# A two-layer diffusion backbone on one core: row form of the first modulation product, half-wise loads and LayerNorm, clock fillers, and router work between pw2's tiles

## The chip, the core and the metric

The kernel runs on one core of a Trainium2 chip. The core has TensorE for matmuls (PE; PEld is its weight load), VectorE (DVE), ScalarE (ACT), GpSimd (POOL) and SyncE (SP), which here only issues DMAs. Each engine works through its own queue in order and waits on semaphores. The metric is the device time of one execution in microseconds (us); lower is better. All data are float32.

## What is computed

The reference, cut to what matters (256 latent tokens `x`, 256 context tokens `ctx`, width 1024, 16 experts, two experts for each token):

```
for i in range(2):
    sh1, sc1, g1, sh2, sc2, g2 = split(silu(c) @ w_mod[i] + b_mod[i], 6)      # also for c_ctx
    h = rmsnorm(x, norm1_g[i]) * (1 + sc1) + sh1
    if i == 1: y = windowed_sink_gqa(h, hc, w_qkv, w_o, sink, rope)           # attention
    else:      # Conformer convolution, for x and for ctx
        a, gate = split(h @ w_pw1 + b_pw1, 2)
        u = depthwise_conv31(a * sigmoid(gate), w_dw) + b_dw
        y = silu(layernorm(u, ln_g, ln_b)) @ w_pw2 + b_pw2
    x = x + g1 * y                                                             # ctx likewise in layer 0
    h2 = rmsnorm(x, norm2_g[i]) * (1 + sc2) + sh2
    s = sigmoid(h2 @ router_w)      # best of 4 groups, then its top 2 experts, weights normed
    x = x + g2 * sum over the two experts of w * ((silu(h2 @ w_gate) * (h2 @ w_up)) @ w_down)
return rmsnorm(x, final_g)
```

## The kernel before

The order of all work is written out by hand: one block of code for each engine, with semaphores between them. No scheduler moves anything.

*Start.* SP loads the four tiles of 128 tokens (L326), then the first third of the modulation weights in eight pieces `k` of 1 MB (L328), then the weights of the first projection pw1 in four quarters, for each its `a` half and its gate half (L331). ACT squares the tokens, DVE scales them, PE transposes them (L781). PE multiplies pieces 0 to 6 of the modulation weights with the conditioning vector in row form (L790): the vector is the stationary operand, the weights stream, and four results stand side by side in one bank. DVE copies the rows (L1064), PE turns them into columns by 16 short matmuls (L804) and adds the last piece in column form, by 16 matmuls with two columns (L809). DVE then makes scale and shift, and DVE and ACT modulate the tokens (L1096, L605).

*Convolution.* For eight chunks `m` PE computes gate and `a` (`pw1_half`, L822), and after each chunk one piece of the second modulation product (L838), for which it waits until all three loads of that piece (L341, L344, L345) have landed. DVE, ACT and POOL share the 31 taps.

*LayerNorm.* PE sums with a matrix of ones: the values (L845) and the squares (L849), both over the chunks. Then follow one Sqrt (L630), one reciprocal (L1142), eight products (L1144), eight Silus (L633), each 512 tokens wide.

*pw2, residual, second norm, router.* `project` (L859) multiplies the four token tiles, 16 matmuls each, into two banks for each tile. DVE adds the residual (`residual`), which needs vectors that POOL has broadcast by DMA (waited for at L1149); ACT squares and takes the root, DVE scales (`second_norm`). Only after all four projections does PE transpose the normed tiles (`router`, L774, `rows_T`), ACT copies them (L649), PE makes the logits of all tiles (L873) and adds their four parts (L879). ACT takes the sigmoid, DVE picks the experts (`route`), PE ranks the tokens (L886).

*Expert stage.* POOL scatters the token rows, sorted by expert, to DRAM (L516), then loads them back tile by tile (L524, four loads ahead). For each tile of 64 rows (a unit) PE transposes (L767), multiplies gate and up (L898) and down (L910). The weights of an expert are 6 MB (gate, up, down), kept in a ring of three slots. SP fills a slot again once the matmuls that read it are done (`refill`, L359). In layer 0 SP issues down of the third expert when the scatter is done. Twenty-two units run in layer 0.

Between the layers the rows are gathered and combined (L558, L684, L1292), normed and projected to queries, keys and values (`PROJECTIONS`, L990). Layer 1 uses `project` and `router` again with two tiles, then the second expert stage.

Of the kernel before, what the change touches and what calls it, by code (L numbers as in the profile page):

```python
# [15 lines left out]
ALU = mybir.AluOpType  # L16
# [3 lines left out]
P = 128  # L20
D = 1024
# [80 lines left out]
def backbone(nc, x, c, ctx_in, c_ctx, w_mod, b_mod, norm1_g, norm2_g, w_pw1, b_pw1, w_dw, b_dw, ln_g, ln_b,  # L102
# [9 lines left out]
    with es:  # L112
# [129 lines left out]
        pw1_in, pw2_in = [sem(f"pw1_in{q}") for q in range(4)], sem("pw2_in")  # L242
# [81 lines left out]
        def _(sp):  # L324
# [4 lines left out]
            for q in range(4):  # L329
                for h in range(2):  # L330
                    sp.dma_start(pw1[q][:, :, h, :], w_pw1[0].rearrange("(j p) n -> p j n", p=P)[:, :, h * D + q * 256:h * D + (q + 1) * 256]).then_inc(pw1_in[q], 16)  # L331
# [24 lines left out]
            def moe_weights(l):  # L356
# [214 lines left out]
        def _(act):  # L571
# [58 lines left out]
            nc.scalar.activation(rs, bank[7][:, :], ACT.Sqrt, bias=eps_t[:, 0:1], scale=1.0 / D).then_inc(std_ready, 1)  # L630
            for m in range(KD):
                act.wait_ge(z_ready, m + 1)
                nc.scalar.activation(u[:, m, :], u[:, m, :], ACT.Silu, bias=lnb_c[:, m:m + 1], scale=lng_c[:, m:m + 1]).then_inc(y_ready, 1)  # L633

            def second_norm(l, ts, base):

                for n, t in enumerate(ts):
# [8 lines left out]
                for n, t in enumerate(ts):  # L646
                    act.wait_ge(h2T_ps, base + n + 1)
                    for half in range(2):
                        last = nc.scalar.activation(h2T[l][:, 4 * half:4 * half + 4, t * P:(t + 1) * P],  # L649
                                                    bank[2 * t + half][:, :].rearrange("p (j t) -> p j t", j=4), ACT.Copy)  # L650
                    last.then_inc(h2T_ready, 1)
                nt = len(ts)

                nc.scalar.activation(spare[0:1, 15:16], eps_t[0:1, 0:1], ACT.Sigmoid)
                act.wait_ge(logitT_ps, l + 1)
                nc.scalar.activation(logitT[:, 0:nt * P], bank[0][:, 0:nt * P], ACT.Copy).then_inc(logitT_ready, 1)
# [106 lines left out]
        def _(pe):  # L763
            at_unit = pe.alloc_register("at_unit")
            def transposes(dst, srcs, signal):
                for i, src in enumerate(srcs):
                    last = nc.tensor.transpose(dst[:, i * P:(i + 1) * P], src, ident)  # L767
                last.then_inc(signal, 1)
# [8 lines left out]
            pe.wait_ge(small_in, 16)  # L777
            for n, t in enumerate(FIRST_ORDER):
# [8 lines left out]
            for k in range(KD - 1):  # L787
                pe.wait_ge(mod0_in[k // 2], 32 if k < 6 else 16)
                for g in range(4):
                    last = nc.tensor.matmul(bank[0][32 * g:32 * g + 32, :], c_wide[k][0], mod0_w[k][:, g * HALF:(g + 1) * HALF],  # L790
                                            start=(k == 0), stop=(k == KD - 2))
            last.then_inc(mod_done, 1)

            pe.wait_ge(first_in, 16 * 10)
            pe.wait_ge(xnT_act, 1 + len(ACT_CHUNKS))
            for m in range(KD):
                last = nc.tensor.transpose(bank[7][:, m * PAR_ROWS:(m + 1) * PAR_ROWS], prm[:, m * P:(m + 1) * P], ident[0:PAR_ROWS, 0:PAR_ROWS])
            last.then_inc(par_ps, 1)
            pe.wait_ge(mod_row, 1)
            pe.wait_ge(xnT_dve, 4)  # L800
            for i in range(4):
                for g in range(4):
                    grp = slice(32 * g, 32 * g + 32)
                    nc.tensor.matmul(bank[1 + g][:, 2 * i:2 * i + 2], modb0[grp, i * P:(i + 1) * P], ident[grp, 32 * g:32 * g + 2],  # L804
                                     start=(i == 0), stop=False)
            pe.wait_ge(mod0_in[4], 16)
            for i in range(4):
                for g in range(4):
                    last = nc.tensor.matmul(bank[1 + g][:, 2 * i:2 * i + 2], mod0_w[KD - 1][:, g * HALF + i * P:g * HALF + (i + 1) * P],  # L809
                                            c_cols[KD - 1], start=False, stop=(i == 3))  # L810
# [41 lines left out]
            def project(lhs, rhs, ts, ready=None):  # L852

                for t in ts:
                    for half in range(2):
                        for j in range(KD):
                            if ready and t == ts[0] and half == 0:
                                pe.wait_ge(ready, j + 1)
                            last = nc.tensor.matmul(bank[2 * t + half][:, :], lhs[:, j, t * P:(t + 1) * P],  # L859
                                                    rhs[:, j, half * HALF:(half + 1) * HALF], start=(j == 0), stop=(j == KD - 1))  # L860
                        last.then_inc(mix_ps, 1)

            def router(l, ts, base):
                for n, t in enumerate(ts):
                    pe.wait_ge(h2_ready, base + n + 1)
                    rows_T(t, h2[l][:, t, :], h2T_ps)
                pe.wait_ge(h2T_ready, base + len(ts))
# [547 lines left out]
```

## Time and profile before

| | us |
|---|---|
| median of 3 runs | 1105.95 (1105.14 to 1106.15) |
| the profiled execution | 1103.71 |
| its span in the profile | 1102.1 |
| PE busy | 894.4 (81%) |
| DVE / ACT / POOL busy | 392.9 / 228.4 / 213.9 |
| chain that ended last | PE 58%, DMA 26%, DVE 5%, issue 4%, ACT 4% |
| DMA moved | 331.45 MB, 301 GB/s over the span |

The profile shows one execution. PE's busy time is the time in which a matmul was under way; a matmul at half the clock is busy for twice as long, so the granted clock is read beside it (1.00 is 2.4 GHz, 0.50 is 1.2 GHz). The chain is followed back from the last instruction to what released each step. A matmul in float32 stands as two records.

### The profile page before, as it was taken

Reading aid. Unit: us, or ns where it says so; the run is one execution under the profiler, and the core shown is the slowest. Engines: PE = TensorE matmul, PEld = TensorE weight load, DVE = VectorE, ACT = ScalarE, POOL = GpSimd, SP = SyncE. Lnnn points to the kernel's source line nnn. Section 1 sums busy time; section 2 is a strip of 40 time slices with the busy share of each in tenths; the row PEclk is TensorE's granted clock in tenths of the full one; section 3 lists DMA queues with packets and bytes.
Section 4 is the critical chain, followed back from the end, with each engine's and each line's share of the span. In section 5 each row is a group of like instructions: output and inputs, shape, how many; then the busy total and the mean of one; then the engine's idle time right before and its main releaser. Section 6 shows DMA issues by size and latency. Waiting matters only on the chain.

```text
span 1102.1 us, 11055 instructions
## 1 busy us (share of the span) xinstructions
PE 894.4 (81%) x3878; PEld 363.2 (33%) x3879; DVE 392.9 (36%) x816; ACT 228.4 (21%) x443; POOL 213.9 (19%) x272
## 2 busy tenths in 40 slices
PE   3999999699328799999998099898719999787781
PEld 2543433244202233333332044564313333222220
DVE  1297878646401111112111334782331212111113
ACT  3154444411200000000000241683300000000001
POOL 0186767400030011111110400000020111011002
PEclk9899999799659999999999599999859999998996
DMA  9989765992776999668999804503465889999964
GB/s 362 353 365 393 302 270 228 413 414 76 308 280 237 411 404 420 230 236 353 405 420 446 292 6 172 229 1 153 178 253 214 315 351 420 422 420 422 422 281 152
DMA packets 58444, 331.45 MB, mean 301 GB/s; under 512 B 5551, under 2 KB 13791, under 8 KB 29598
## 3 DMA queue, kind: packets, MB, share of 16 engines
q1 hardware_dynamic: 42272, 278.41, 62.8%
q0 software_dynamic: 15616, 51.92, 12.6%
q8 instruction: 28, 0.46, 0.2%
q10 hardware_dynamic: 510, 0.51, 0.1%
q14 instruction: 18, 0.15, 0.0%
HBM read 304.00 MB, written 26.90 MB: 300 GB/s over the span
## 4 chain that ended last, share of the span: by engine, by line
PE 58%; DMA 26%; DVE 5%; issue 4%; ACT 4%; POOL 2%; SPq 1%; POOLq 0%; DVEq 0%; ACTq 0%
DMA W<-in_moe_w_up 22%; PE bank L898 15%; PE bank L822 10%; PE bank L859 8%; PE bank L910 7%; PE bank L990 5%; PE bank L838 2%; PE bank L767 2%; PE bank L1022 2%; PE bank L1039 2%; POOL P L489 1%; DMA W<-xs_d,slot 1%; ACT W L729 1%; DMA P<-xs_d 1%; POOL xs_d L516 1%
## 5 line engine op out<-in xcount | busy, mean ns | idle before, releaser
L898 PE MATMUL bank<-W,P 128*64 128x512 f32 x1280 | 302.5, 628 | 47.5 <-DMA W<-in_moe_w_up 33.1
L898 PEld LDWEIGHTS bank<-W,P 128*64 128x64 f32 x1280 | 93.8, 144 | 227.4 <-issue 222.3
L1257 DVE COPY P<-bank 128x512 f32<-128x512 f32 x42 | 29.1, 692 | 346.2 <-PE bank L767 346.2
L910 PE MATMUL bank<-W,P 128*64 128x512 f32 x640 | 146.1, 598 | 1.8 <-DVE E L1279 1.2
L528 POOL DMA_DIRECT2D xs_d<-E x76 | 40.6, 535 | 458.8 <-ACT E L672 236.4
L822 PE MATMUL bank<-W 128*128 128x512 f32 x256 | 114.0, 605 | 1.6 <-DVE W L1096 1.6
L489 POOL TENSOR_TENSOR P<-P,prod 128x512 f32<-128x512 f32 x80 | 101.8, 1272 | 51.8 <-ACT prod L617 40.9
L666 ACT ACTIVATE P<-bank 128x256 f32<-128x256 f32 x40 | 15.4, 384 | 393.3 <-PE bank L898 393.3
L1131 DVE SCALAR_TENSOR_TENSOR bank<-vpad,par,bank 128x512 f32<-128x512 f32 x144 | 96.1, 748 | 0.0
L859 PE MATMUL bank<-W,P 128*128 128x512 f32 x192 | 85.4, 607 | 6.6 <-ACT P L633 5.9
L767 PE MATMUL bank<-small,P 128*128 128x128 f32 x248 | 48.7, 307 | 47.0 <-DVE P L1263 43.6
L822 PEld LDWEIGHTS bank<-W 128*128 128x128 f32 x256 | 48.9, 193 | 65.9 <-issue 65.9
L910 PEld LDWEIGHTS bank<-W,P 128*64 128x64 f32 x640 | 42.8, 136 | 76.7 <-issue 76.7
L767 PEld LDWEIGHTS bank<-small,P 128*128 128x128 f32 x248 | 30.9, 164 | 111.0 <-issue 63.3
L617 ACT ACTIVATE prod<-vpad,par 128x512 f32<-128x512 f32 x80 | 56.0, 719 | 34.8 <-POOL P L489 34.8
L990 PE MATMUL bank<-W,P 128*128 128x512 f32 x128 | 57.5, 609 | 1.7 <-ACT P L593 1.7
L859 PEld LDWEIGHTS bank<-W,P 128*128 128x128 f32 x192 | 37.3, 195 | 54.2 <-issue 51.7
L1273 DVE COPY P<-bank 128x256 f32<-128x256 f32 x40 | 17.0, 425 | 94.7 <-PE bank L767 94.7
L1263 DVE COPY P<-P 128x512 f32<-128x512 f32 x44 | 27.4, 622 | 35.2 <-DMA P<-xs_d 35.2
L516 POOL DMA_INDIRECT xs_d<-P,slot x4 | 3.9, 987 | 182.9 <-DVE slot L1249 181.9
L990 PEld LDWEIGHTS bank<-W,P 128*128 128x128 f32 x128 | 24.8, 196 | 31.9 <-issue 31.9
L838 PE MATMUL bank<-W,cs 128*32 128x512 f32 x288 | 32.5, 594 | 0.0
(230 smaller groups left out, 689.2 us busy)
## 6 DMA issues: line engine op xcount, KB each, us to landing
W<-in_moe_w_gate SPq DMA_DIRECT2D x32, 2048.0 KB, 11.0
W<-in_moe_w_up SPq DMA_DIRECT2D x32, 2048.0 KB, 15.5
W<-in_moe_w_down SPq DMA_DIRECT2D x32, 2048.0 KB, 13.9
W<-in_w_mod SPq DMA_DIRECT2D x16, 2048.0 KB, 11.8
W<-in_w_mod SPq DMA_DIRECT2D x12, 1024.0 KB, 16.0
P<-xs_d POOLq DMA_DIRECT2D x44, 256.0 KB, 7.1
xs_d<-E POOLq DMA_DIRECT2D x76, 128.0 KB, 6.0
xs_d<-prod POOLq DMA_DIRECT2D x1, 8704.0 KB, 43.7
```

What stands on the lines that cost most here:

```text
L489: nc.gpsimd.tensor_tensor(u[:, m, :], u[:, m, :], prod[:, n % PB, :], ALU.add).then_inc(prod_added, 1)
L528: pool.dma_start(xs_d[bass.ds(at, tile), h * D // g:(h + 1) * D // g], src[h * tile:(h + 1) * tile, 0:D // g]).then_inc(signal, 16)
L617: nc.scalar.activation(to.rearrange("p (s t) -> p s t", s=2), vpad[:, m % 2, :, k:k + SEQ], ACT.Copy, scale=wdw[:, k, m:m + 1]).then_inc(p ...
L767: last = nc.tensor.transpose(dst[:, i * P:(i + 1) * P], src, ident)
L822: last = nc.tensor.matmul(bank[b][:, :], pw1[m // 2][:, j, half, m % 2 * P:(m % 2 + 1) * P], hT0[:, j, :], start=(n == 0), stop=(n == KD - 1))
L838: last = nc.tensor.matmul(bank[0][32 * g:32 * g + 32, :], c_wide[m][q], modk_w[m % 2][q][:, g * HALF:(g + 1) * HALF], start=(m == 0 and q ...
L859: last = nc.tensor.matmul(bank[2 * t + half][:, :], lhs[:, j, t * P:(t + 1) * P], rhs[:, j, half * HALF:(half + 1) * HALF], start=(j == 0) ...
L898: last = nc.tensor.matmul(bank[0][TILES[l] * h:TILES[l] * (h + 1), 0:2 * F // g].rearrange("p (u f) -> p u f", u=2), xt[:, j, q, :], gu_w[ ...
L910: last = nc.tensor.matmul(bank[2][TILES[l] * h:TILES[l] * (h + 1), 0:D // g], ht[:, j, q, :], d_w[slot][:, n * q + j, h * D // g:(h + 1) * ...
L990: last = nc.tensor.matmul(bank[b][:, :], hT1[:, j, t * P:(t + 1) * P], wqkv[:, j, cols * HALF:(cols + 1) * HALF], start=(j == 0), stop=(j ...
L1131: conv.then(V_.scalar_tensor_tensor(to, tap, wdw[:, k, m:m + 1], to, ALU.mult, ALU.add))
L1257: V_.tensor_copy(XT[l].rearrange("p (j q t) -> p j q t", j=n, q=g), bank[4][:, 0:D // g].rearrange("p (j t q) -> p j q t", j=n, q=g)).then ...
```

## The change

Eight edits, made together:

1. The last piece of the first modulation product is computed in row form too; the column form (L809) is gone. The parameter transposes (L797) move ahead of that piece.
2. In each quarter of pw1's weights the gate half is loaded first; PE's first gate half waits for it alone, the first `a` half for `pw1_low`.
3. LayerNorm's end runs in two halves of 256 tokens: two Sqrt, two reciprocals, 16 products, 16 Silus; pw2's tiles 0 and 1 need the first half alone, tiles 2 and 3 the second.
4. `keep_clock` issues matmuls of 128x512 whose result nobody reads: 8 at the start, 2 after the sums, 4 after the squares, 6 ahead of the wait for the mask, 25 (layer 0) or 16 (layer 1) behind the ranks, 24 between the layers.
5. PE transposes normed tile t-1 behind the projection of tile t, so it waits there for DVE's `h2_ready`.
6. ACT copies the transposed tile behind the root of the next tile.
7. The logits come in two parts: all tiles but the last, and the last.
8. In layer 0 SP issues down of the third expert only when the fourth load of rows has landed.

```diff
-                for h in range(2):
-                    sp.dma_start(pw1[q][:, :, h, :], ...).then_inc(pw1_in[q], 16)
+                for h in (1, 0):
+                    sp.dma_start(pw1[q][:, :, h, :], ...).then_inc(pw1_in[q] if q or h else pw1_low, 16)
...
                 sp.wait_ge(routed, l + 1)
                 if l == 0:
                     sp.wait_ge(scattered, 32 * NT)
+                    sp.wait_ge(x_landed[0][XB - 1], 16)
                     down(2, at[2])
...
-            nc.scalar.activation(rs, bank[7][:, :], ACT.Sqrt, ...).then_inc(std_ready, 1)
-            for m in range(KD):
-                act.wait_ge(z_ready, m + 1)
-                nc.scalar.activation(u[:, m, :], u[:, m, :], ACT.Silu, ...).then_inc(y_ready, 1)
+            for h in range(2):
+                nc.scalar.activation(rs[:, h * SEQ:(h + 1) * SEQ], bank[7][:, h * SEQ:(h + 1) * SEQ], ACT.Sqrt, ...).then_inc(std_ready, 1)
+            for h in range(2):
+                for m in range(KD):
+                    act.wait_ge(z_ready, h * KD + m + 1)
+                    uh = u[:, m, h * SEQ:(h + 1) * SEQ]
+                    nc.scalar.activation(uh, uh, ACT.Silu, ...).then_inc(y_ready, 1)
...
+            def keep_clock(b, count):
+                for _ in range(count):
+                    nc.tensor.matmul(bank[b][:, :], ident, small[:, 0:HALF], start=True, stop=True)
...
             pe.wait_ge(small_in, 16)
+            keep_clock(7, 8)
...
             def pw1_half(m, half, b, signal):
-                if m == 0 or (half and m % 2 == 0):
+                if m == 0:
+                    pe.wait_ge(pw1_in[0] if half else pw1_low, 16)
+                elif half and m % 2 == 0:
                     pe.wait_ge(pw1_in[m // 2], 32)
...
             last.then_inc(sum_ps, 1)
+            keep_clock(5, 2)
...
+            keep_clock(5, 4)
...
+            def mixed_and_routed(l, lhs, rhs, nt, ready=None):
+                for t in range(nt):
+                    project(lhs, rhs, t, ready)
+                    if t:
+                        h2_T(l, t - 1)
+                logits(l, 0, nt - 1)
+                h2_T(l, nt - 1)
+                logit_sums(l, 0, 0, nt - 1)
+                logits(l, nt - 1, nt)
+                logit_sums(l, 1, nt - 1, nt)
+                keep_clock(7, 6)
                 pe.wait_ge(mask_ready, l + 1)
...
                 last.then_inc(rank_ps, 1)
+                keep_clock(7, 25 if l == 0 else 16)
...
-            project(u, pw2, range(NT), y_ready)
-            router(0, range(NT), 0)
+            mixed_and_routed(0, u, pw2, NT, y_ready)
             moe(0)
+            keep_clock(7, 24)
...
-            project(oT, wo, range(NX))
-            router(1, range(NX), NT)
+            mixed_and_routed(1, oT, wo, NX)
...
-            dve.wait_ge(std_ready, 1)
-            step(V_.reciprocal(rs, rs))
-            for m in range(KD):
-                V_.tensor_tensor(u[:, m, :], u[:, m, :], rs, ALU.mult).then_inc(z_ready, 1)
+            for h in range(2):
+                tok = slice(h * SEQ, (h + 1) * SEQ)
+                dve.wait_ge(std_ready, h + 1)
+                step(V_.reciprocal(rs[:, tok], rs[:, tok]))
+                for m in range(KD):
+                    V_.tensor_tensor(u[:, m, tok], u[:, m, tok], rs[:, tok], ALU.mult).then_inc(z_ready, 1)
```

PE from the start to the first projection, before (`bank` is PSUM, W the large weight buffer, `cs` the conditioning vector, E the parameter rows):

```order
L781 MATMUL bank<-small,P 128x128 x32
L790 MATMUL bank<-W,cs 32x512 x28
L797 MATMUL bank<-small,E 128x39 x8
L804 MATMUL bank<-small,W 128x2 x16
L809 MATMUL bank<-cs,W 128x2 x16
L822 MATMUL bank<-W 128x512 x32
```

and PE in the same place after the change:

```order
L780 MATMUL bank<-small 128x512 x8
L799 MATMUL bank<-small,P 128x128 x32
L814 MATMUL bank<-W,cs 32x512 x28
L810 MATMUL bank<-small,E 128x39 x8
L814 MATMUL bank<-W,cs 32x512 x4
L823 MATMUL bank<-small,W 128x2 x16
L838 MATMUL bank<-W 128x512 x32
```

Eight fillers stand ahead of the token transposes, four row matmuls have taken the place of the 16 column matmuls, and the parameter transposes stand in front of them.

PE in layer 0 from the projection pw2 to the mask, before (`rw` is the router's weight, `sg` the copied logits):

```order
L859 MATMUL bank<-W,P 128x512 x64
L774 MATMUL bank<-small,W 128x128 x32
L873 MATMUL bank<-P,rw 32x512 x8
L879 MATMUL bank<-small,sg 128x16 x4
L886 MATMUL bank<-msk,small 128x80
```

and after, from the four fillers behind the squares on:

```order
L780 MATMUL bank<-small 128x512 x4
L876 MATMUL bank<-W,P 128x512 x32
L791 MATMUL bank<-small,W 128x128 x8
L876 MATMUL bank<-W,P 128x512 x16
L791 MATMUL bank<-small,W 128x128 x8
L876 MATMUL bank<-W,P 128x512 x16
L791 MATMUL bank<-small,W 128x128 x8
L893 MATMUL bank<-P,rw 32x384 x8
L791 MATMUL bank<-small,W 128x128 x8
L900 MATMUL bank<-small,sg 128x16 x3
L893 MATMUL bank<-P,rw 32x128 x8
L900 MATMUL bank<-small,sg 128x16
```

The 32 transposes stood behind all 64 projection matmuls; now eight of them stand in front of the third and of the fourth tile's projection each, so those projections are queued behind a wait for DVE.

PE from the ranks to the first unit of layer 0's expert stage, before:

```order
L886 MATMUL bank<-msk,small 128x32
L886 MATMUL bank<-msk,small 128x16
L767 MATMUL bank<-small,P 128x128 x4
L947 TENSOR_LOAD more
L947 ISA x2
```

and after:

```order
L919 MATMUL bank<-msk,small 128x32
L919 MATMUL bank<-msk,small 128x16
L780 MATMUL bank<-small 128x512 x25
L784 MATMUL bank<-small,P 128x128 x4
L981 TENSOR_LOAD more
L981 ISA x2
```

The 25 fillers stand between the ranks and the first transposition of rows.

## Rows read from the trace of the kernel before

**Rows 1.** The chain that ended last: start us, us, what; pieces of the whole span.

```profile
39.60 29.95 PE bank L822 x64
...
216.61 57.68 PE bank L859 x128
...
316.17 6.88 DMA P<-xs_d
...
325.72 9.62 PE bank L898 x32
...
366.95 5.54 issue
...
385.52 7.02 PE bank L898 x32
...
503.34 17.76 DMA W<-in_moe_w_up
...
897.25 18.06 DMA W<-in_moe_w_up
```

**Rows 2.** The timeline at the start, PE: start us, us, engine line op out<-in xcount.

```profile
32.38 5.63 PE L809 MATMUL bank<-cs,W 128*128 128x2 f32 x32
```

**Rows 3.** Line L328, its last two loads: issue times, then issue to landing.

```profile
L328 SPq DMA_DIRECT2D W<-in_w_mod x2: 438/448/457, 6.2 to 6.7; - x2
...
DMA to landing us min/median/max: 23.2/24.2/25.2
```

**Rows 4.** Line L345, its first load, and the timeline of the weight load behind it.

```profile
L345 SPq DMA_DIRECT2D E<-in_w_mod x1: 431/431/431, 51.5 to 51.5; - x1
...
DMA to landing us min/median/max: 17.8/17.8/17.8
...
69.48 0.16 PEld L838 LDWEIGHTS bank<-W,cs 128*32 128x32 f32 x8 [0.76 <-DMA E<-in_w_mod]
```

**Rows 5.** The timeline at LayerNorm's end, ACT and DVE; in brackets idle time and releaser.

```profile
210.81 0.69 ACT L630 ACTIVATE W<-bank,eps_t 128x512 f32<-128x512 f32 x1
211.53 3.35 DVE L1142 RECIPROCAL W<-W 128x512 f32<-128x512 f32 x1 [6.58 <-ACT W L630]
215.65 5.75 ACT L633 ACTIVATE P<-P,par 128x512 f32<-128x512 f32 x8 [2.85 <-DVE P L1144]
```

**Rows 6.** The timeline of DVE behind pw2's first tile.

```profile
232.86 2.36 DVE L1149 SCALAR_TENSOR_TENSOR W<-W,E 128x1024 f32<-128x1024 f32 x2 [12.95 <-DMA E<-in_conv_b_pw]
...
244.45 1.28 DVE L1174 TENSOR_TENSOR W<-W 128x512 f32<-128x512 f32 x2
```

**Rows 7.** The timeline of PE in layer 0's router.

```profile
279.71 1.97 PE L774 MATMUL bank<-small,W 128*128 128x128 f32 x8 [2.81 <-DVE W L1174]
...
294.87 2.31 PE L886 MATMUL bank<-msk,small 128*128 128x80 f32 x10 [6.58 <-DVE msk L1223]
```

**Rows 8.** Windows, PE alone: stretch, length, busy us (records), granted clock, DMA share, GB/s.

```profile
290.00:323.80 33.80, 2.31 (x10) 0.50 0.73 286
```

**Rows 9.** DVE's first copy of rows in layer 0; landing of L524's loads in layer 1.

```profile
323.14 0.62 DVE L1263 COPY P<-P 128x512 f32<-128x512 f32 x1 [22.34 <-DMA P<-xs_d]
...
DMA to landing us min/median/max: 2.8/3.2/4.4
```

**Rows 10.** The timeline of PE behind the gap between the layers.

```profile
630.67 1.95 PE L774 MATMUL bank<-small,W 128*128 128x128 f32 x8 [23.81 <-ACT W L698]
```

**Rows 11.** The chain that ended last, in the projections to queries, keys and values.

```profile
634.33 8.95 PE bank L990 x16
...
658.78 6.87 PE bank L990 x16
```

**Rows 12.** The timeline of PE in layer 1's router and at the stage behind it.

```profile
791.28 1.77 PE L774 MATMUL bank<-small,P 128*128 128x128 f32 x8 [4.57 <-DVE P L1174]
...
803.63 1.46 PE L886 MATMUL bank<-msk,small 128*128 128x48 f32 x6 [5.93 <-DVE msk L1223]
...
822.07 1.11 PE L767 MATMUL bank<-small,P 128*128 128x128 f32 x4 [16.97 <-DVE P L1263]
```

More of the change, by code:

```diff
@@ L645, in second_norm @@
                     nc.scalar.activation(rstd[:, t:t + 1], ssq_h[:, 1, t:t + 1], ACT.Sqrt, bias=ssq[:, t:t + 1], scale=1.0 / D).then_inc(sqrt2_done, 1)
[L646 to L652, printed above, removed]
+                    if n:
+                        turned(n - 1, t - 1)
                 nc.scalar.activation(spare[0:1, 15:16], eps_t[0:1, 0:1], ACT.Sigmoid)
-                act.wait_ge(logitT_ps, l + 1)
-                nc.scalar.activation(logitT[:, 0:nt * P], bank[0][:, 0:nt * P], ACT.Copy).then_inc(logitT_ready, 1)
+                logits_out(0, 0, nt - 1)
+                turned(nt - 1, nt - 1)
+                logits_out(1, nt - 1, nt)
                 act.wait_ge(logit_ps, l + 1)
@@ L803, in _ @@
                     grp = slice(32 * g, 32 * g + 32)
[L804 to L810, printed above, removed]
+                    last = nc.tensor.matmul(bank[1 + g][:, 2 * i:2 * i + 2], modb0[grp, i * P:(i + 1) * P], ident[grp, 32 * g:32 * g + 2],
+                                            start=True, stop=True)
             last.then_inc(mod_cols, 1)
             def pw1_half(m, half, b, signal):
-                if m == 0 or (half and m % 2 == 0):
+                if m == 0:
+                    pe.wait_ge(pw1_in[0] if half else pw1_low, 16)
+                elif half and m % 2 == 0:
                     pe.wait_ge(pw1_in[m // 2], 32)
@@ L850, in _ @@
                 last.then_inc(sq_used if m < KD - 1 else var_ps, 1)
[L852 to L867, printed above, removed]
-                pe.wait_ge(par_in, 16 * 4)
-                pe.wait_ge(vpad_zero, 5)
+            keep_clock(5, 4)
+            def project(lhs, rhs, t, ready=None):
+                for half in range(2):
+                    for j in range(KD):
+                        if ready and t in (0, NX) and half == 0:
+                            pe.wait_ge(ready, t // NX * KD + j + 1)
+                        last = nc.tensor.matmul(bank[2 * t + half][:, :], lhs[:, j, t * P:(t + 1) * P],
+                                                rhs[:, j, half * HALF:(half + 1) * HALF], start=(j == 0), stop=(j == KD - 1))
+                    last.then_inc(mix_ps, 1)
@@ L871, in router, with h2_T, logits @@
+            def h2_T(l, t):
+                pe.wait_ge(h2_ready, l * NT + t + 1)
+                rows_T(t, h2[l][:, t, :], h2T_ps)
+            def logits(l, t0, t1):
+                pe.wait_ge(h2T_ready, l * NT + t1)
+                if t0 == 0:
+                    pe.wait_ge(par_in, 16 * 4)
+                    pe.wait_ge(vpad_zero, 5)
+                cols = slice(t0 * P, t1 * P)
                 for r in range(2):
                     for g in range(4):
[L873 to L874 removed]
+                        last = nc.tensor.matmul(bank[0][32 * g:32 * g + 32, cols], rw[:, 4 * r + g, :],
+                                                h2T[l][:, 4 * r + g, cols], start=(r == 0), stop=(r == 1))
@@ L875, in router, with logit_sums @@
                 last.then_inc(logitT_ps, 1)
-                pe.wait_ge(logitT_ready, l + 1)
-                for t in ts:
+            def logit_sums(l, part, t0, t1):
+                pe.wait_ge(logitT_ready, 2 * l + part + 1)
+                for t in range(t0, t1):
                     last = nc.tensor.matmul(bank[0][:, t * NE:(t + 1) * NE], logitT[:, t * P:(t + 1) * P], stack4, start=True, stop=True)
-                last.then_inc(logit_ps, 1)
+                if part:
+                    last.then_inc(logit_ps, 1)
```

42 lines of the change are left out of this document (25 added, 17 removed).

## The prediction, made before the changed kernel was run

> **What bounds the kernel now.** I read the chain of work that ended last first, because it says where a saved microsecond can reach the end. It runs through TensorE (PE) in the first projection (pw1) from 39.60 to 69.55, through pw2 from 216.61, through the entry into the first expert stage (316 to 385), then over to the weight stream (from 503 in layer 0, from 897 in layer 1) [rows 1]. In both expert stages PE's progress decides at first when the weight stream gets its slots, and only later the stream decides. So an expert stage that begins earlier ends earlier by as much, and a gain ahead of it counts in full, unless another thing arrives late on the way. Second I looked for such late arrivals: landings of DMAs, and waits of the vector engine (DVE) on them. Third I read the granted clock by stretch, for the fillers.
>
> The sum is made against the profiled execution, 1103.71 us (span 1102.1), which lies 2.24 under the median of 1105.95; the gain is then taken off the median.
>
> **Start: row form, gate half first, eight fillers.** Before, the 16 two-column matmuls of the last weight piece run from 32.38 to 38.0 [rows 2]. They go; in their place PE runs four matmuls of the row form once the piece has landed, at 6.7 + 25.2 = 31.9 [rows 3], then DVE copies the row and the 16 short turns follow. That puts the scales 2.3 to 3.4 earlier, and pw1 starts at about 36.2 to 37.3, not 39.60 [rows 1]; the gate half now stands right behind that piece in the queue and is no later than it needs to be. The eight fillers end at about 18 to 19, when the first tile to transpose is ready, and the DMA of the weights sets the pace behind them. But PE then runs 29.95 of pw1 [rows 1] and reaches the first piece of the second modulation product. The last part of that piece was issued at 51.5 and lands 17.8 later, at 69.3, and PE's weight load of 69.48 already waited for it [rows 4]. The DMA engines are full from the start, and the change only permutes their bytes. So PE arrives 2.3 to 3.4 early and waits: this whole part is worth 0.1 (ends -2, if the clock falls in that wait, and +0.2). From there the convolution runs as before.
>
> **LayerNorm in halves, fillers, and the tile-by-tile router of layer 0.** The end of LayerNorm was one root of 0.69, one reciprocal of 3.35, then eight products, and eight Silus in 5.75 [rows 5]. In halves the first product waits for half of the root and of the reciprocal (2.0 instead of 4.0), and the first Silu takes 0.36 to 0.72; pw2 starts about 2.5 earlier. It also starts at the full clock (2.4 GHz) if the four fillers bridge the gap: before, 64 matmuls took 57.68 [rows 1] where 0.86 each (6.87 for eight, [rows 11]) makes 55.0, so the beginning ran at 1.2 GHz. So the first two tiles would be through near 241.4 instead of 246.8. Now the in-order wait decides: PE must transpose tile 0 before it may begin tile 2, and tile 0 is ready on DVE at 244.45 + 1.28 = 245.7, since DVE stood until 232.86 for broadcast vectors that come by DMA [rows 6]. Nothing in the change moves those. So PE idles some 4 us, transposes (0.9 to 1.9), and starts tile 2 at 246.7 to 247.7, no earlier than before; the idle stretch may cost clock (nothing, or as much as at the first unit, 2.6, see below; I take 2.1), and the second turn 0.9. The last projection ends 3.7 later than before (ends 0.8 and 4.4): this takes what LayerNorm gave, and more.
>
> It is paid back behind it. Before, PE ended pw2 at 274.29 [rows 1], transposed the last tile at 279.71 and finished the logits at 294.87 - 6.58 = 288.3 [rows 7]: 14.0. With three tiles already turned and multiplied, behind the last tile's ready mark (5.4 after the projection) come a transposition of 0.9 to 1.8, a copy of 1.1, 128 columns of logits, a short copy and one sum: 8.8 to 11.4. I take 10.1, a gain of 3.9 (2.6 to 5.2). The six fillers then take 5.2 at full clock, up to 7.5 if it has to rise first, against 6.58 until the mask [rows 7], and the ranks (2.31, [rows 7]) take half. Together +0.5 (-1 to +1.1).
>
> **Entry into the first expert stage.** The first rows were loaded in 6.88 [rows 1] while down(2) moved beside them; the same load with no weights beside it, in layer 1, took 3.2 [rows 9]. The new wait puts down(2), and with it SP's whole queue of refills, behind the fourth load; the next refill has to wait for PE's first unit anyway, about 7 us later. Gain 3.7 (0 to 4.1). Room from ranks to the first transposition is then 26.6 - 3.7 = 22.9 (297.18 to 323.8, [rows 7, 9]); 25 fillers take 21.5, so they fit, by 1.4. The granted clock, 0.50 (1.2 GHz) from 290 to 323.8 with PE busy for 2.31 [rows 8], is then full at the first unit: 9.62 against the later 7.02 [rows 1], and 0.5 for transposes and their wait: +3.1 (0 to 3.1).
>
> **Between the layers.** 24 fillers take 20.6 in an idle stretch of 23.81 [rows 10]. They leave 3 us idle, one transposition, and 1.7 of waiting; I expect the clock to fall again around it. Full clock would give 0.9 (half of the 1.95 of eight transposes, [rows 10]) and 2.1 (8.95 against 6.87, [rows 11]). I take 0.7 of these 3.0 (0 to 3.0).
>
> **Layer 1.** Tile 0 is ready there long before PE is through with tile 1, so nobody stalls. From the last transposition at 791.28 to the end of the logits took 803.63 - 5.93 - 791.28 = 6.4 [rows 12]; only 128 columns remain: +2.2 (1 to 3). Six fillers stand against 5.93 of waiting [rows 12], likely at half the clock at first: -0.5 with the ranks (-2 to +0.7). Sixteen fillers (13.8) end 3 us ahead of the first transposition (16.97, [rows 12]); the first unit gains 0.3 (0 to 2.6).
>
> **Sum.** 0.1 - 3.7 + 3.9 + 0.5 + 3.7 + 3.1 + 0.7 + 2.2 - 0.5 + 0.3 = 10.3. All low ends together make -6, all high ends 22. 1105.95 - 10.3 gives 1095.6.
>
> **One rule against the row.** PE stands 5.54 before its fourth unit with nothing shown that it waits for [rows 1], and never again so long in that stage; I leave it as it is. The Trainium skill, page "Runtime: NRT & Kernel Launch", section "Instruction fetch mechanics", says that a taken branch to code outside the fetched window stalls the engine until that code has come by DMA. By that rule the new instructions ahead of the loop move its code, and the stall may go (5.5 more gained, 1090) or come twice (1101); no run here shows which.
>
> **Rivals.**
> *The fillers don't hold the clock.* They end with idle time behind them; if it falls each time, the terms of the first unit (3.1), the gap between the layers (0.7) and layer 1 (0.3) go, and fillers at half the clock stand before the masks: 1105.95 - 5.5 = 1100.5. For it: idle stretches of 3 us remain. Against: only 1.4 remains where 3.1 is at stake. Chance 0.22.
> *The early gains get through, or the stall of 5.54 goes.* If the vectors land some 5 us earlier, PE doesn't stop before tile 2, and 5 more are won; the stall is worth as much. 1090 with one, 1085 with both. Against: the queue of these transfers is unchanged. Chance 0.14.
> *The fillers are in the way (slower).* They stand in PE's queue ahead of the real work. If the clock isn't granted to them, each takes 1.72: 25 take 43.0 in a room of 22.9, 24 take 41.3 in 23.8, 16 take 27.5 in 17.0, and the two sixes run over by 3.7 and 4.4. That is 56 late, plus 4 of clock terms lost, so some 1156 at the worst. The first expert stage is late from the second filler at half the clock on, and the kernel is slower than before once the runs together overrun by 10.3. Against: back-to-back matmuls of this shape had the full clock after 5 us in pw2. Chance 0.07.
> *It doesn't do what it says.* If the load of rows isn't faster without down(2), and the stop before tile 2 costs its upper end, 3.7 and 0.7 go: 1100.0, which the range holds. Chance 0.07.
>
> **How the numbers follow.** The forecast, 1095.5, has 0.50, and its own range is 1091 to 1099. The range of 8 in 10 takes in the first rival and most of the second: 1087 to 1104. A measurement of this kernel can tell about 0.2%, 2.2 us, from no change. Faster holds the forecast (0.50), most of the first rival (0.17), the second (0.12) and most of the last (0.04): 0.83. What is left of these three, 0.10, spreads to both sides of the 0.2%: same 0.08, and slower 0.09 with the third rival.
>
> **What would show it.** PE starts pw1 near 37 and then waits about 2 to 3 us before the first matmuls of the second modulation product. pw2 starts near 213 to 214 with clock 1.00, PE idles near 241 to 246 and waits for DVE. The last projection ends at 277 to 280, the logits at 286 to 290. The first load of rows takes about 3, the first unit about 7. I am wrong if the wait at 69 isn't there, if PE passes tile 0 without stopping, or if PE runs fillers when the rows are there.

## The result, and the profile after

| | before | after |
|---|---|---|
| time, median | 1106.38 us (1102.96 to 1110.29) | 1102.66 us (1095.62 to 1105.29) |
| ratio of after to before | | 0.9966, 95% interval 0.9955 to 0.9977 |
| profiled execution: time, span | 1103.71, 1102.1 us | 1103.24, 1101.1 us |
| mean granted clock of TensorE | 0.916 | 0.948 |

The change is faster by about 3.7 us, where 10.3 were forecast (10.9 if its 1095.5 is held against this 1106.4); the interval of the ratio does not reach 1. The time lies in the range that was given, near its upper end, and the sign is right; the size is not. The chain of work that ended last, of after, in its order of time (start, duration, what):

```profile
51.57 17.71 DMA E<-in_w_mod
...
209.30 23.28 DMA E<-in_conv_b_pw
...
247.57 14.24 PE bank L876 x32
261.81 0.89 PE bank L791 x8
262.70 13.75 PE bank L876 x32
...
312.73 3.17 DMA P<-xs_d
318.11 7.09 PE bank L932 x32
327.97 6.53 issue
334.50 8.42 PE bank L932 x32
...
384.98 7.09 PE bank L932 x32
...
748.92 27.75 PE bank L876 x64
...
787.33 7.23 PE bank L780 x12
...
813.80 9.40 PE bank L932 x32
825.99 6.96 issue
832.94 10.07 PE bank L932 x32
```

L932 is the gate and up product of a unit (L898 before), L876 a projection (L859), L791 the turn of a tile (L774), L780 a filler. Against [rows 1, 4, 6]: the second modulation product still waits at 69 for its weights, pw2's broadcast vectors still land near 233, the first rows are loaded in 3.17 instead of 6.88, and the first unit takes 7.09 at full clock instead of 9.62. Then come two lines that were not forecast: 6.53 and 6.96 of "issue", each ahead of the second unit of an expert stage. Before, the stops of this kind in layer 0 were 1.28, 2.46 and 5.54, the last being the one of [rows 1]; in layer 1 they were 1.05 and, at the seventh unit, 2.47.

The wait ahead of the second turn, from TensorE's timeline of after (what stands in brackets is the idle time before, and what ended it), and the ends of the logits and of the wait for the masks, to be read against [rows 6, 7]:

```profile
245.60 1.97 PE L791 MATMUL bank<-small,W 128*128 128x128 f32 x8 [5.00 <-DVE W L1209]
...
285.25 0.40 PE L900 MATMUL bank<-small,sg 128*128 128x16 f32 x2 [0.40 <-ACT sg L650]
...
292.43 1.18 PE L919 MATMUL bank<-msk,small 128*128 128x80 f32 x10
```

Step by step, gains in us from the starts in the two traces:

| step | forecast | measured | from |
|---|---|---|---|
| start | 0.1 | 0.2 | second modulation product, 69.55 to 69.3 |
| LayerNorm, pw2, wait for tile 0 | -3.7 | -2.4 | last projection's end, 274.29 to 276.45, less the 0.2 of the start |
| last projection to logits | 3.9 | 4.8 | 14.0 to 9.2 |
| masks and ranks, layer 0 | 0.5 | 0.9 | scatter starts at 297.56, not 301.09 |
| first rows | 3.7 | 4.1 | first unit starts at 318.11, not 325.72 |
| clock of the first unit | 3.1 | 2.5 | 9.62 to 7.09 |
| gap between the layers, to wo | 0.7 | -3.2 | ahead by 12.4 at 618.31, by 9.2 at 748.92 |
| router, masks, ranks of layer 1 | 1.7 | 0.8 | scatter at 799.12, not 809.10 |
| layer 1's first unit | 0.3 | 0.3 | 9.67 to 9.40 |
| stops, layer 0 | 0 | 2.2 | ahead by 10.1 behind the first unit, by 12.4 at 618.31 |
| stops, layer 1 | 0 | -8.9 | ahead by 10.4 behind the first unit, by 1.55 at the fifth |

At the first unit of layer 1 the change is 10.2 ahead (813.80 against 823.97), close to the 10.0 that the terms up to there add up to, though a gain of 2.2 that nobody forecast covers a loss between the layers. At the fifth unit it is ahead by 1.55 (870.80 against 872.35), and the span ends 1.0 earlier. So 8.6 go from the start of the first unit to that of the fifth, where the forecast had 0.3 to win.

### The profile page after: what moved, and what is told of

It reads as the page before. It is cut to its first block, busy times and chain, and to the rows that moved or that the text cites. A ratio compares the mean times of both kernels' runs of the same rounds, so it can differ in the third digit from the quotient of the medians.

```text
span 1101.1 us, 11453 instructions
## 1 busy us (share of the span) xinstructions
PE 969.7 (88%) x4068; PEld 392.9 (36%) x4069; DVE 394.0 (36%) x825; ACT 231.1 (21%) x454; POOL 213.9 (19%) x272
## 4 chain that ended last, share of the span: by engine, by line
PE 47%; DMA 32%; SPq 6%; DVE 5%; issue 4%; POOL 3%; ACT 3%; POOLq 0%; DVEq 0%; ACTq 0%
DMA W<-in_moe_w_up 25%; PE bank L932 13%; PE bank L838 8%; PE bank L944 6%; PE bank L1024 5%; PE bank L876 5%; SPq L331 4%; PE bank L854 2%; DMA E<-in_conv_b_pw 2%; PE bank L784 2%; PE bank L1056 2%; PE bank L1073 2%; DMA E<-in_w_mod 2%; POOL P L490 1%; DMA W<-xs_d,slot 1%
## 5 line engine op out<-in xcount | busy, mean ns | idle before, releaser
L932 PE MATMUL bank<-W,P 128*64 128x512 f32 x1280 | 303.7, 628 | 50.1 <-DMA W<-in_moe_w_up 33.8
L932 PEld LDWEIGHTS bank<-W,P 128*64 128x64 f32 x1280 | 94.6, 144 | 230.2 <-issue 225.4
L780 PE MATMUL bank<-small 128*128 128x512 f32 x182 | 86.4, 634 | 9.3 <-DMA small<-small_c 8.9
L876 PE MATMUL bank<-W,P 128*128 128x512 f32 x192 | 83.8, 597 | 0.9 <-ACT P L748 0.7
L838 PEld LDWEIGHTS bank<-W 128*128 128x128 f32 x256 | 48.8, 193 | 65.4 <-issue 65.4
L1024 PE MATMUL bank<-W,P 128*128 128x512 f32 x128 | 58.7, 619 | 1.7 <-ACT P L594 1.7
L780 PEld LDWEIGHTS bank<-small 128*128 128x128 f32 x182 | 36.8, 205 | 54.3 <-issue 45.1
L876 PEld LDWEIGHTS bank<-W,P 128*128 128x128 f32 x192 | 36.6, 192 | 46.2 <-issue 44.5
## 6 DMA issues: line engine op xcount, KB each, us to landing
W<-in_w_mod SPq DMA_DIRECT2D x12, 1024.0 KB, 14.8
```

Of the source, the lines that this page charges most:

```text
L780: nc.tensor.matmul(bank[b][:, :], ident, small[:, 0:HALF], start=True, stop=True)
L838: last = nc.tensor.matmul(bank[b][:, :], pw1[m // 2][:, j, half, m % 2 * P:(m % 2 + 1) * P], hT0[:, j, :], start=(n == 0), stop=(n == KD - 1))
L932: last = nc.tensor.matmul(bank[0][TILES[l] * h:TILES[l] * (h + 1), 0:2 * F // g].rearrange("p (u f) -> p u f", u=2), xt[:, j, q, :], gu_w[ ...
L1024: last = nc.tensor.matmul(bank[b][:, :], hT1[:, j, t * P:(t + 1) * P], wqkv[:, j, cols * HALF:(cols + 1) * HALF], start=(j == 0), stop=(j ...
```

## Experiments

### What the stop is

The instruction that TensorE's sequencer is in during a stop has rows of its own, if one asks for its source line. It is the branch that an expert without a second unit takes, `with pe.If(n > 0)`: L950 before, L984 after. Durations in ns are the smallest, the median and the largest; first before in layers 0 and 1, then after:

```profile
L950 PEldq COMPARE_BRANCH  x5: 213/462/6800, 337.7 to 394.9; - x5
L950 PEldq COMPARE_BRANCH  x4: 77/202/3278, 836.0 to 893.4; - x4
```

```profile
L984 PEldq COMPARE_BRANCH  x6: 77/377/5762, 327.6 to 394.4; - x6
L984 PEldq COMPARE_BRANCH  x4: 77/480/6226, 825.6 to 891.8; - x4
```

Most of these branches take 0.08 to 0.5; two of after take 1.40 and 0.88, and in each stage one or two take 3 to 7. With n = 0 it jumps over three written-out units, 348 instructions of TensorE. In the DMA view of after, from 327.6 to 333.4, one packet stands beside the weights that is no data:

```profile
q1 hardware_dynamic: 301, 2.34, 96.6%
q8 instruction: 1, 0.02, 1.0%
```

Each branch of 0.88 and more in before, after and e2 has such a packet in its time or just ahead of it, and ends 1.3 to 1.5 behind the packet's end. This is what the Trainium skill says in "Runtime: NRT & Kernel Launch", section "Instruction fetch mechanics": a taken branch to code outside the fetched window waits until that code has come by DMA. The row fits the rule; that it is the cause was still to be shown, by moving code that never runs.

**e1, e2, e3: the same work, code in other places.** On TensorE a helper puts matmuls behind a branch that always steps over them:

```diff
+ def stepped_over(count):
+     pe.reg_mov(never, 0)
+     with pe.If(pe.snap(never) > 0):
+         for _ in range(count):
+             nc.tensor.matmul(bank[7][:, :], ident, small[:, 0:HALF], start=True, stop=True)
...
+ stepped_over(35)      # e1; 22 in e2, 11 in e3
  pe.wait_ge(small_in, 16)
...
+ stepped_over(12)      # e1 and e3, in each expert inside If(n > 2); not in e2
...
  keep_clock(7, 24)
+ stepped_over(5)       # e1; 9 in e2; e3 has neither of the two lines
```

> The changed kernel with the expert code moved (22 and 9 matmuls that never run) to the place relative to the fetched blocks that it had in the kernel before. Theory (code fetch): the pattern of the kernel before comes back: in layer 0 the branch of the first expert takes under 1 us, those of the second and third 3 to 7 each, the fourth under 1; in layer 1 the first under 1 and the fourth about 3. Layer 0 loses 2 to 6 against the change, layer 1 wins 5 to 8: 1097 to 1101. Rival (weights, rows or DMA load): the stop stays before the second expert in both layers, 1102 to 1103.

Measured: 1094.81 us, ratio 0.9898 (0.9871 to 0.9924), 7.9 less than the change as it was, and below what was expected. The pattern is the one forecast: in layer 0 the four branches take 0.44, 3.85, 5.96 and 0.33, in layer 1 the first 0.35 and the fourth 3.35 (before: 0.46, 3.73, 6.80, 0.33; 0.33 and 3.28). From the first to the fifth unit of layer 1 it takes 48.2, not 57.0. Rows of e2, L993 being this branch:

```profile
L993 PEldq COMPARE_BRANCH  x5: 213/441/5955, 331.0 to 388.9; - x5
L993 PEldq COMPARE_BRANCH  x4: 84/216/3346, 832.1 to 889.5; - x4
```

Layer 0 loses 2.8 against the change (69.6 from the first to the sixth unit, 66.9 in after), as forecast. The stop follows the place of the code; weights, rows and semaphores are the same. The rival falls.

> The changed kernel with code that never runs put between its parts on TensorE: 35 matmuls ahead of the first wait, 5 behind the fillers between the layers, 12 in each expert, all behind a branch that is always taken. No executed work changes. Theory (code fetch): the 5.76 us that the branch over the unused units of the first expert takes in layer 0, and the 6.23 in layer 1, are waits for the code behind it, and depend on where the code lies. With the code moved like this the eight first branches should take under 1 us each; the first expert stage ends some 6 earlier, the second 6 earlier again, and 3 more because the clock doesn't fall in the stop: 1086 to 1091. Rival (weights or rows are late there, or the DMA engines are full): the stop is where it was, 6 to 7 us, and the time stays at 1102 to 1103.

Measured: 1098.98, ratio 0.9941 (0.9919 to 0.9962). All eight first branches take under 0.45, as expected; the time is 8 above what was expected. Part of the wait had only moved, into the middle of units (timeline of e1; L941 is the gate and up product):

```profile
338.10 7.32 PE L941 MATMUL bank<-W,P 128*64 128x512 f32 x25 [1.89 <-issue]
...
366.06 5.74 PE L941 MATMUL bank<-W,P 128*64 128x512 f32 x25 [2.05 <-issue]
```

Here too an instruction packet ends just ahead of the matmul that goes on, at 336.8 and 364.6, 1.4 earlier: these are waits for code inside a unit, behind no branch. Layer 1 wins what it should (57.0 to 49.8 from the first to the fifth unit), layer 0 only 1.5 (66.9 to 65.4 from the first to the sixth). In the one trace of e1 the scatter of layer 0 also starts 3.9 later than in that of after, with the same work ahead of it: pw2's vectors come 1.4 later there, and the granted clock is lower behind the wait for tile 0 (the next projection takes 15.79, not 14.45) and in the logits.

> The kernel before with nothing but code that never runs (11 matmuls ahead of the first wait, 12 in each expert). Theory (code fetch): its long branches, 3.73 and 6.80 in layer 0 and 3.28 in layer 1, go to under 1 each; 9 to 10 are won in layer 0 and 1 to 3 in layer 1: 1093 to 1097. So the place of the code would be worth as much as all edits of the change together. Rival: the stops belong to the weights: 1105 to 1108 as before.

Measured: 1109.37, ratio 1.0031 (1.0012 to 1.0050): slower, not faster, so this expectation missed. The long branches are gone (the largest in layer 0 is 0.44), but stops inside units stand in their place, in layer 1 too, where the kernel before had hardly lost anything:

```profile
841.56 7.05 PE L907 MATMUL bank<-W,P 128*64 128x512 f32 x23 [0.84 <-issue]
...
868.42 5.37 PE L907 MATMUL bank<-W,P 128*64 128x512 f32 x24 [1.70 <-issue]
```

Layer 0 wins 5.1 from the first to the sixth unit (66.3, not 71.4), but layer 1 takes 53.9 instead of 48.4 from the first to the fifth, and the clock falls at the start of attention (below). In e1 and e3 the moved code traded one stop for another; the next two runs have less code between two experts.

**e5, e6: shorter code.** One edit on TensorE, in the change (e5) and in the kernel before (e6):

```diff
  with pe.If(n > 0):
-     unit(slot, slot, use)
-     with pe.If(n > 1):
-         unit(slot, slot, use)
-         with pe.If(n > 2):
-             with pe.Fori(3, MAXJ[l]) as j:
-                 with pe.If(j < n + 1):
-                     unit(slot, slot, use)
+     with pe.Fori(0, n):
+         unit(slot, slot, use)
```

> The changed kernel with one edit on TensorE: the second and further units of an expert run in one loop of n rounds, not in three written-out copies and a guarded loop. With n = 0 the branch then steps over 117 instructions, not 348. Executed matmuls and their order are the same. Theory (the stop is a wait for code that a long branch jumps to): no branch over 1 us and no stop inside a unit in either stage; the span from the first unit to the sixth in layer 0 falls from 66.9 to 58 to 61, that from the first to the fifth in layer 1 from 57.0 to 47 to 49; 1087 to 1093. Rival (the weights set the pace behind the first expert anyway): the stops go and the units then wait for weights instead, 1099 to 1103.

Measured: 1087.01, ratio 0.9838 (0.9815 to 0.9860), 15.7 less than the change. In e5's rows no branch is long, and no stop stands inside a unit:

```profile
L984 PEldq COMPARE_BRANCH  x5: 208/320/371, 328.3 to 375.9; - x5
L984 PEldq COMPARE_BRANCH  x5: 74/208/328, 820.4 to 891.0; - x5
```

First to fifth unit of layer 1: 48.7. First to sixth of layer 0: 62.3, a little above what was expected, since 2.9 of waiting for weights comes up there and the second unit takes 8.78.

> The kernel before with the same single edit. Theory: its long branches (3.73, 6.80 and 3.28 us) go; first to sixth unit in layer 0 from 71.4 to 59 to 62, layer 1 nearly as it was (48.4): 1096 to 1101. The difference to the kernel with all edits and the short code is then what the edits are worth when no code is late: 8 to 12 by the sum of the prediction without its clock terms in layer 1. Rival (weights set the pace): 1103 to 1107.

Measured: 1100.16, ratio 0.9941 (0.9923 to 0.9959). Layer 0 takes 62.5 from the first to the sixth unit; layer 1 takes 51.5 from the first to the fifth, not the 48.4 of before, as its first two units take 9.93 and 9.84. So the long code cost the kernel before 6.2 and the change 15.7, and with the short code the edits of the change are worth 1100.16 - 1087.01 = 13.1. Not all of the 15.7 are seen as stops: of the 14.8 between the spans of after and e5, 8.3 lie between the first and the fifth unit of layer 1 and 1.5 from the first unit of layer 0 to the first product of qkv, but 3.8 at the start of attention, where the clock falls in after and not in e5, and whether late code causes that isn't shown.

### The other terms

**e4, e11: the wait ahead of down(2) taken out,** with the long code and the short:

```diff
  sp.wait_ge(scattered, 32 * NT)
- sp.wait_ge(x_landed[0][XB - 1], 16)
  down(2, at[2])
```

> The changed kernel without the new wait ahead of the third expert's down weights (the code of TensorE is the same, instruction for instruction). By the sum of the prediction the first load of rows takes 6 to 7 us again, the first unit starts 3.7 later, and so does the end: 1106. Rival: the load of rows is as fast, and the time stays at 1102 to 1103. Third possibility: with the weights through earlier the DMA engines are emptier when the branch of the first expert waits, its 5.76 become 3 to 4, and 2 of the 3.7 come back: 1104.

> The changed kernel with short code and without the new wait ahead of the third expert's down weights. By the sum of the prediction 3.7 slower (2.5 to 4.5): 1090 to 1091.5, first rows in 6 to 7. With the long code the same step lost 5.6, and part of that may have been the stops. Rival: no loss, 1086 to 1088.

Measured: e4 1108.29, ratio 1.0017 (0.9998 to 1.0037), 5.6 more than the change; e11 1096.00, ratio 0.9898 (0.9882 to 0.9915), 9.0 more than e5. The load of rows is slow again, 6.64 in e4. In both the step is worth more than the 3.7 of the sum: the fillers now end early, TensorE idles 3.34 behind them, and the first unit starts at half the clock (1.2 GHz; granted 0.50 from 326 to 332 in e11). In e4 the first expert's stop is no shorter (7.2 of "issue", 6.5 in after), so the third possibility falls. From e11's timeline:

```profile
324.63 0.66 PE L783 MATMUL bank<-small,P 128*128 128x128 f32 x4 [3.34 <-DVE P L1292]
326.07 10.00 PE L931 MATMUL bank<-W,P 128*64 128x512 f32 x32 [0.79 <-DVE P L1286]
```

From the scatter to the first unit it takes 24.0 there, not 20.2, and the unit 2.9 longer: 6.7 of the 9.0 are these two. The traces differ ahead of the edit as well: e11's scatter starts 3.5 later than e5's with the same work before it, so the rest can't be put down to the edit.

**e7: tile 0 turned one projection later** (short code):

```diff
  project(lhs, rhs, t, ready)
- if t:
-     h2_T(l, t - 1)
+ if t > 1:
+     h2_T(l, t - 2)
  ...
+ h2_T(l, nt - 2)
```

> As the changed kernel with short code, and in pw2 tile t-2 (not t-1) is turned behind projection t. The prediction said that TensorE waits for tile 0 ahead of projection 2 and loses 3.7. Theory: with one more tile of work ahead of that wait it goes, the last projection ends 3 to 5 earlier and the logits 3 to 4 earlier, so 3 to 4 less than the changed kernel with short code. Rival: the clock falls elsewhere, or the vector engine's last tile sets the end anyway: within 1 of it.

Measured: 1084.06, ratio 0.9798 (0.9779 to 0.9817), 3.0 less than e5. Projections run without a break to 255.98, and the turn behind the last starts at 270.59 against 276.37 in e5. The in-order wait is real; of these 5.8, 3.1 are left at the end of the logits, which run at half the clock in e7 (granted 0.50 from 275 to 283.6), and 2.5 where the scatter starts.

**e8: no fillers** (short code; every `keep_clock` call left out, nothing else).

> As the changed kernel with short code, without any of the filler matmuls (output unchanged). By the prediction's terms the fillers are worth 3.1 at the first unit, 0.7 between the layers, 0.3 in layer 1, 1 to 2 at the start of pw2, and cost 0 to 0.5 ahead of the masks: 4 to 6 slower than with them. Rival (they don't hold the clock, and in layer 1 they stand in the way of the ranks at half the clock): within 2.

Measured: 1090.08, ratio 0.9855 (0.9835 to 0.9875): by the medians all fillers together are worth 3.1, below the 4 to 6, but more than half of this interval lies inside that of e5, so it isn't sure that they win at all. In the traces the first unit of layer 0 takes 9.18 without them and 7.09 with them; layer 1's first unit takes 8.69 and 8.41. Between the layers they win nothing (123.8 from the first product of qkv to wo without them, 124.0 with them).

**e9, e10: the start, and LayerNorm's end, as they were** (short code; the hunks of the diff for them undone, fillers kept).

> The changed kernel with short code, and the start as it was before: the last weight piece in 16 matmuls of two columns, both halves of pw1's first piece awaited, the vector engine's two copies in the old order; the eight fillers stay. The prediction gave this part 0.1, since TensorE waits at 69 for the second modulation product's weights anyway. Theory: pw1 starts 2 to 3 later, the wait at 69 shrinks by as much, and the time stays within 1 of the changed kernel with short code (1087.0). Rival: the early start counts after all, 2 to 3 slower.

> The changed kernel with short code, and LayerNorm's end in one piece again (one root, one reciprocal, eight products, eight Silus over all tokens); fillers stay. Theory: pw2 starts 2 to 3 later, but TensorE still has to wait for tile 0 ahead of projection 2, at 245 to 246 in either form, so the time stays within 1 of 1087.0. Rival: the halves count, 2 to 3 slower.

Measured: e9 1087.80, ratio 0.9833 (0.9813 to 0.9853), which is e5's. The early start is worth nothing that can be told from the times. In the one trace of e9, of a run of 1095.66, the wait at 69 is gone, and the second modulation product starts at 71.19, 2.0 later than in e5, as pw1 starts at 40.67. e10 1089.46, ratio 0.9843 (0.9824 to 0.9862): 2.4 above e5 by the medians, though the intervals overlap almost wholly, so it is inconclusive. In its trace pw2 starts 2.4 later, and the turn of tile 0 stands where it stood, after 0.95 of waiting instead of 4.8, which is what the theory says of this place:

```profile
245.49 1.16 PE L788 MATMUL bank<-small,W 128*128 128x128 f32 x8 [0.95 <-DVE W L1199]
```

**e12: filler counts** (short code, tile 0 later): 27 for 24 between the layers, 19 for 16 behind layer 1's ranks, 5 for 6 ahead of the masks.

> Short code and the later turn as in the run before this set, and three more fillers in two places (27 between the layers, 19 behind layer 1's ranks) and one less ahead of the masks (5). In layer 1 the first unit took 9.36 after an idle stretch of 3.0 behind the fillers, and between the layers the first turn took 1.90 and the first projection 8.80 after one of 2.9. Theory: with some 0.4 of idle time left the clock stays up, 2.2 and 2 to 3 are won, and 1 ahead of layer 1's masks: 1078 to 1081 against 1084.1. Rival: the clock falls in any gap, or the fillers overrun, and nothing is won: 1083 to 1086.

Measured: 1078.48, ratio 0.9765 (0.9743 to 0.9787), the lowest median here, 24 below the change; two of its five runs, 1082.51 and 1083.73, lie among those of e7 (1081.87 to 1085.67). With the idle stretch ahead of layer 1's first turn cut from 3.01 to 0.75, the first unit has the full clock (2.4 GHz), 7.09 for 9.36 in e7; first e7, then e12:

```profile
803.94 1.12 PE L784 MATMUL bank<-small,P 128*128 128x128 f32 x4 [3.01 <-DVE P L1294]
805.84 9.36 PE L933 MATMUL bank<-W,P 128*64 128x512 f32 x32 [0.78 <-DVE P L1288]
```

```profile
799.88 0.66 PE L784 MATMUL bank<-small,P 128*128 128x128 f32 x4 [0.75 <-DVE P L1294]
801.33 7.09 PE L933 MATMUL bank<-W,P 128*64 128x512 f32 x32 [0.78 <-DVE P L1288]
```

Between the layers the first turn takes 1.16, not 1.90, but the first product 8.80 as before. Of the 5.6 against e7, layer 1's first unit explains 2.3; one filler less ahead of the masks brings the ranks 0.8 nearer to the logits in layer 0 and 0.9 in layer 1. In layer 0 the scatter starts 5.9 earlier in this trace, but 5.3 of that are there when the logits end, ahead of every edit: from 275 to 283.6 e7 has the clock at 0.50, and e12 has it at 1.00 throughout its logits. So part of the 5.6 is a difference between executions, and not the doing of the edits.

## Why the prediction missed

**The step that failed** is "PE stands 5.54 before its fourth unit with nothing shown that it waits for [rows 1], and never again so long in that stage; I leave it as it is." A stop for which the profile names no releaser was carried over as if it were a fixed cost at that place, and so stood in the sum with 0, where the traces show 2.2 won in layer 0 and 8.9 lost in layer 1. It is a wait for code behind a branch, and every instruction ahead of the loop moves it. In the change it stands at the first expert of both layers, and e5 and e6 price it: 15.7 with the change, 6.2 before. The 9.4 between the measured 3.7 and the 13.1 of e5 against e6 go with the long code, by these runs; up to 3.8 of them may be the clock at the start of attention, whose cause is open. The sentences on the rule had the other way out, that the stop "may ... come twice (1101)", and the time came within 2 of it. That is in part luck: the stop didn't come twice in its stage. In layer 0 the two of 3.73 and 6.80 became one of 5.76 and a short one, which wins 2.2, and layer 1 got one of 6.23 at its first expert, where it counts, for one of 3.28 ahead of its seventh unit, where the chain goes over to the weight stream [rows 1]. Nor did that way out get a chance among the rivals; rival two counted only the case in which the stop goes.

**Right, with numbers of the trace:** pw1 at 37.12 and the wait of 2.94 behind it; pw2 at 212.9; tile 0 as the in-order wait (5.00, and e7 shows what it costs); the last projection at 276.45 and the logits at 285.7, both a little ahead of their windows; rows in 3.17 and the first unit in 7.09. The terms of layer 0 are inside their bounds. The lower end of the first one, "if the clock falls in that wait", comes in some traces: in e2, e7, e8 and e11 the granted clock is 0.50 to 0.75 from 69.2 to 72, after a wait of 2.3 to 3.4, and the first projection ends at 181.1 to 181.3. In after, e1, e4, e5, e10 and e12 the clock stays up after a wait of 1.3 to 3.5, and it ends at 179.4 to 179.7. So the early start wins nothing there and at times costs some 1.7.

**Missed in size:** the wait for the rows was to be worth 3.7 and is worth 5.6 to 9.0 by the medians, 6.7 of it seen in e11's trace, because the early rows are also what the fillers need to reach the first unit; the two terms were not separate. The fillers are worth 3.1 in all by the medians, if that. The gap between the layers was to win 0.7 with no loss in its bounds and lost 3.2 in the trace of after: the first turn won 0.8, but 1.2 went in the first projection (10.17 at L1024, 8.95 at L990 in [rows 11]) and 2.7 at the start of attention. There the clock falls in some traces (0.57 from 692 to 700 in after) and not in others (1.00 in before and e5). From qkv's first product to wo it takes 127.5 to 127.7 in after, e1, e2, e3 and e4, and 123.8 to 125.0 in before and e5 to e12, with a shorter fall in e7 and e10 to e12; e3 and e6 are both the kernel before but for code, and differ. What decides it was not found.

**Rivals.** "The fillers don't hold the clock" named 1100.5, near the result, but for another reason: at layer 0's first unit they do hold it. In layer 1 they don't (9.40), and the six ahead of the masks stand on the chain there (787.33, 7.23).

## What to carry to other kernels

A stop with "issue" as its only reason is a question, not a constant: ask for the rows of the branch that stands there, and for instruction packets in the DMA view, before a change adds or removes code ahead of it. Where an engine jumps over unrolled code that seldom runs, put that code into a loop; here it was worth 15.7 in the changed kernel and 6.2 in the one before. And price a filler together with what ends the wait that it bridges: where 2.9 to 3.3 us of idle time were left here between the fillers and the first turn of an expert stage, its first unit took 8.4 to 10.1, and with 0.75 to 2.1 it took 7.09. Before a difference of some us between two kernels is put down to an edit, look whether their traces already differ ahead of it.

## What the hardware showed beyond that

How long late code holds TensorE goes with how full the DMA engines are. The windows of the long branches of before, and of after below them (stretch, length, busy times, granted clock, busy share of the DMA engines, GB/s):

```profile
348.80:352.50 3.70, 2.29 (x12) 0.72 (x8) 0.42 (x1) 0.60 (x1) 0.62 (x2) 1.00 0.31 44
364.70:371.50 6.80, 2.25 (x12) 0.68 (x8) 0.42 (x1) 0.60 (x1) 1.61 (x3) 1.00 1.01 413
893.40:896.70 3.30, 2.28 (x12) 0.70 (x8) 0.98 (x2) 0.00 (x0) 0.00 (x0) 1.00 0.30 52
```

```profile
327.60:333.30 5.70, 0.37 (x2) 0.18 (x2) 0.42 (x1) 0.00 (x0) 0.00 (x0) 0.74 0.97 402
825.60:831.80 6.20, 0.39 (x2) 0.19 (x2) 0.42 (x1) 0.00 (x0) 0.00 (x0) 0.75 0.99 410
```

With a third of the DMA time taken a stop is 3.3 to 3.7, with all of it 5.7 to 6.8 (e2: 3.8 and 3.4 against 5.9). The two shorter stops of after, 1.40 and 0.88, began when the packet was already on its way. In after both long stops fell where the weights stream at full rate. A stop isn't all that takes the clock from the unit behind it, as e1's expectation had it: that unit took 8.42 and 10.07 in after, but 8.78 in both layers of e5 too, where no branch is long, and 7.09 in both of e7.

And only the first pass pays, as far as this loop shows. In before, from 390 to 600, while the loop of three experts branches back again and again, no packet of q8 comes; these are the three queues of that stretch:

```profile
q1 hardware_dynamic: 8349, 67.00, 78.2%
q0 software_dynamic: 3008, 8.92, 11.3%
q14 instruction: 2, 0.02, 0.0%
```

By the 348 instructions of three units, the three experts of the loop, of four written-out units each, are some 1,400 instructions of TensorE in before, an estimate; the jump back over all of them fetched nothing. The Trainium skill, "Runtime: NRT & Kernel Launch", section "Instruction fetch mechanics", gives TensorE 128 KiB, that is 2,048 instructions; a loop of this size that stays where it is fits that.
